# Gate totals and the row of token scales by transfers in the prefix steps of a hybrid decoder

## The edit

The totals are no longer products. The suffix sums are now made for each tile by itself; the first row of each (the sum over all 128 tokens of that tile) goes through Exp into one partition, is stored to a scratch tensor in DRAM, and read back with channels on partitions as `eglC`, a decay per tile. The state of C then takes two decays a step, one per tile, with the state products kept apart by tile. The row of token scales is, from step 1 on, `rstd` stored to DRAM token by token and read back to all partitions by a broadcasting transfer; step 0 keeps the product. SyncE issues the four transfers in the slots `diag`, `rstd_row`, `total` and `sums`, and waits there for what each needs.

```diff
@@ -1458,7 +1458,10 @@
         solved = solved.rearrange("p c n d -> p (c n) d")
         egl = sb("egl", [P, SPANS, TILES, 2])
         eye_d = sb("eye_d", [P, D])
-        SB, SC, eglC = sb("SB", [P, 2, D]), sb("SC", [P, 2, D]), sb("eglC", [P, 2])
+        SB, SC, eglC = sb("SB", [P, 2, D]), sb("SC", [P, 2, D]), sb("eglC", [P, TILES, 2])
+        total_row = ls[0:1, :, 0:BW]
+        scales_dram, totals_dram = (nc.dram_tensor(name, shape, F32, kind="Internal").ap() for name, shape in
+                                    (("scales", [2, TOKENS]), ("totals", [1, TILES * BW])))
 
...
@@ -1531,17 +1541,14 @@
 
 
         taken = { "F0": ("f_in", 1), "F1": ("f_in", 2),
-                 "I": ("vC_ready", 2), "AK": ("keys_in", 1), "AV": ("values_in", 2), "row": ("row_ready", 1),
-                 "suffix": ("kx_ready", 1), "total": ("eglC_ready", 1), "dsc": ("SC_ready", 2),
+                 "I": ("vC_ready", 2), "AK": ("keys_in", 1), "AV": ("values_in", 2),
+                 "suffix": ("kx_ready", 1), "dsc": ("SC_ready", 4),
                  "sums": ("egl_ready", 2), **{g: ("e_rows", n + 1) for n, g in enumerate(SAMPLE_GROUPS)}}
         bank_of, before, users, under_way = {}, {}, [[], []], {}
         for turn_no, (name, s, k) in enumerate(ORDER):
-            small = {"rstd_row": ("row",), "suffix": ("suffix",), "total": ("total",), "dsc": ("dsc",), "sums": ("sums",)}
+            small = {"suffix": ("suffix",), "dsc": ("dsc",), "sums": ("sums",)}
             begun = (name.split()[1],) if name.startswith("project") and k == 0 else small.get(name, ())
             for g in begun:
-                if (g, s) == ("row", 0):
-                    bank_of[g, s], before[g, s] = turned[:, 0, :], None
-                    continue
                 n = min(range(2), key=lambda n: (n in under_way.values(), users[n][-1][0] if users[n] else -1))
@@ -1677,13 +1684,55 @@
                 need(sp, "SC_ready", STEPS - 1)
                 sp.dma_start(io["state_c"], SC[:, :, :]).then_inc(stored, 16)
 
+            def row_out(s):
+
+                need(sp, "rstd_ready", s)
+                if s > 2:
+                    need(sp, "row_in", s - 3)
+                sp.dma_start(scales_dram[s % 2].rearrange("(t p) -> p t", p=P), rstd[:, s % 2, 0:TILES],
+                             allow_slow_non_contiguous=True)\
+                    .then_inc(S["row_out"][0], 16)
+
+            def row_in(s):
+
+                need(sp, "row_out", s - 1)
+                if s >= 2:
+                    need(sp, "kv_in", s - 2)
+                    if s - 2 >= KV_FROM:
+                        need(sp, "keys_in", s - 2 - KV_FROM)
+                sp.dma_start(rstd_row[:, s % 2, :], scales_dram[s % 2:s % 2 + 1, :].broadcast_to([P, TOKENS]))\
+                    .then_inc(S["row_in"][0], 16)
+
+            def totals_out(s):
+
+                need(sp, "total_in", s)
+                free(sp, "eglC_ready", s)
+                sp.dma_start(totals_dram.rearrange("o (t n) -> o t n", t=TILES), total_row).then_inc(S["totals_out"][0], 16)
+
+            def totals_in(s):
+
+                need(sp, "totals_out", s)
+                free(sp, "SC_ready", s)
+                sp.dma_start(eglC[:, :, :], totals_dram.rearrange("o (t a p) -> p (o t) a", t=TILES, a=2),
+                             allow_slow_non_contiguous=True).then_inc(S["eglC_ready"][0], 16)
+
             for name, s, k in ORDER:
                 if name == "C" and s == STEPS - 1 and k == STEP_SPANS - 1:
                     fetch_own()
+                if name == "diag" and s:
+                    row_out(s)
+                if name == "rstd_row" and s:
+                    row_in(s)
+                    if s == 1:
+                        fetch_rows(2)
+                if name == "total":
+                    totals_out(s)
+                if name == "sums":
+                    totals_in(s)
                 if name == "project E0" and k == 0:
                     sp.wait_ge(gates_out, 16 * (OWN_END - STEPS))
@@ -1761,11 +1810,10 @@
                 if k == KD - 1 and (g[0] == "F" or part == 1):
                     done(last, {"k": "kv_ps", "v": "kv_ps", "F": "f_ps", "I": "i_ps", "A": "att_ps"}[g[0]])
 
-            def row(s):
-
-                need(pe, "diag_ready", s)
-                bank_free(pe, "row", s)
-                done(mm(bank_of["row", s][:, 0:TOKENS], ones[:, :], diag, start=True, stop=True), "row_ps")
+            def first_row():
+
+                need(pe, "diag_ready", 0)
+                done(mm(turned[:, 0, 0:TOKENS], ones[:, :], diag, start=True, stop=True), "row_ps")
 
             def suffix_sums(s):
 
@@ -1774,35 +1822,25 @@
                     pe.wait_ge(masks_in, 16)
                 bank_free(pe, "suffix", s)
                 out = bank_of["suffix", s]
-                mm(out[:, BW:], suffix, ls[:, 1, 0:BW], start=True, stop=True)
-                mm(out[:, 0:BW], suffix, ls[:, 0, 0:BW], start=True, stop=False)
-                done(mm(out[:, 0:BW], ones[:, :], ls[:, 1, 0:BW], start=False, stop=True), "suffix_ps")
-
-            def total_sums(s):
-
-                need(pe, "ls_ready", s)
-                bank_free(pe, "total", s)
-                for pair in range(2):
-                    for t in range(TILES):
-                        last = mm(bank_of["total", s][:, pair:pair + 1], ls[:, t, pair * P:(pair + 1) * P], ones[:, 0:1],
-                                  start=(t == 0), stop=(t == TILES - 1))
-                done(last, "total_ps")
+                for t in range(TILES):
+                    last = mm(out[:, t * BW:(t + 1) * BW], suffix, ls[:, t, 0:BW], start=True, stop=True)
+                done(last, "suffix_ps")
 
             def hgrn_state(s):
                 need(pe, "kg_ready", s)
                 need(pe, "vC_ready", s)
                 bank_free(pe, "dsc", s)
-                for h in range(H):
-                    for t in range(TILES):
-                        cols = slice(h * D, (h + 1) * D)
-                        last = mm(bank_of["dsc", s][h % 2 * D:(h % 2 + 1) * D, h // 2 * D:(h // 2 + 1) * D], kg[:, t, cols], vC[:, t, cols],
-                                  start=(t == 0), stop=(t == TILES - 1))
+                for t in range(TILES):
+                    for h in range(H):
+                        cols, to = slice(h * D, (h + 1) * D), (t * 2 + h // 2) * D
+                        last = mm(bank_of["dsc", s][h % 2 * D:(h % 2 + 1) * D, to:to + D], kg[:, t, cols], vC[:, t, cols],
+                                  start=True, stop=True)
                 done(last, "dsc_ps")
 
             def turn(s):
 
                 need(pe, "kvc_ready", s)
-                need(pe, "row_ready", 0) if s == 0 else free(pe, "solved_ready", s)
+                need(pe, "first_row", 0) if s == 0 else free(pe, "solved_ready", s)
                 for t in range(TILES):
                     for n in range(4):
                         last = nc.tensor.transpose(turned[:, t, n * P:(n + 1) * P],
@@ -1963,9 +2005,9 @@
                 need(act, "lnx", s)
                 done(do(own, own, ACT.Exp, scale=-0.5), "rstd_ready")
 
-            def row(s):
-                need(act, "row_ps", s)
-                done(do(rstd_row[:, s % 2, :], bank_of["row", s][:, 0:TOKENS], ACT.Copy), "row_ready")
+            def first_row():
+                need(act, "row_ps", 0)
+                done(do(rstd_row[:, 0, :], turned[:, 0, 0:TOKENS], ACT.Copy), "first_row")
 
             def split(s, q):
                 ks = slice(2 * q, 2 * q + 2)
@@ -2024,10 +2066,12 @@
                 need(act, "lab_steps", s, 2)
                 done(do(lab[:, :, :], lab[:, :, :], ACT.Ln, bias=ones[:, 0:1]), "lab_steps")
 
+            def first_of_tiles(s):
+
+                need(act, "suffix_ps", s)
+                done(do(total_row, bank_of["suffix", s][0:1, :].rearrange("o (t n) -> o t n", t=TILES), ACT.Exp), "total_in")
+
             def kept_keys(s):
-                need(act, "total_ps", s)
-                free(act, "SC_ready", s)
-                done(do(eglC[:, :], bank_of["total", s][:, 0:2], ACT.Exp), "eglC_ready")
                 need(act, "kx_ready", s)
                 done(do(kg, kg, ACT.Exp), "kg_ready")
 
@@ -2141,13 +2187,10 @@
                 dve.wait_ge(w_high, LOW_UP_TO[-1] + k + 1)
                 stt(w_parts[1][:, k, W_ATT:], rows[:, k % 2, :], normw[:, k:k + 1], w_parts[0][:, k, W_ATT:], M, SUB)                    .then_inc(w_low, 1)
 
-            def diagonal(s):
-                need(dve, "rstd_ready", s)
-                free(dve, "row_ps", s)
-                if 2 <= s < STEPS + 2:
-                    need(dve, "decay_in", s - 2)
+            def first_diagonal():
+                need(dve, "rstd_ready", 0)
                 for t in range(TILES):
-                    done(ts(diag[:, t * P:(t + 1) * P], ident[:, :], rstd[:, s % 2, t:t + 1], None, M), "diag_ready")
```

(50 more changed lines are left out.)

## What the kernel has to compute

```python
def _rms(x, w):
    return x * lax.rsqrt(jnp.mean(x * x, axis=-1, keepdims=True) + NORM_EPS) * w

p = _rms(x, norm_w) @ w_in                    # all mixers' inputs
f = lbh + (1.0 - lbh) * jax.nn.sigmoid(fr)    # HGRN2; lbh is 0 for a single layer
log_f = jnp.log(f)
kh, vh = (1.0 - lbh) * jax.nn.sigmoid(-fr), heads(i)
# S_t = diag(f_t) S_(t-1) + k_t v_t^T; over a block of tokens:
#   S <- exp(sum of log_f) * S + sum_t (k_t * exp(sum of log_f after t)) v_t^T
```

## Where the time went without the edit

| What | Value |
| --- | --- |
| median of 3 runs | 1291.47 us (1289.93 to 1291.53) |
| profiled execution, span of its slowest core (6) | 1285.2 us |
| spans of the 8 cores | 1263.9 to 1285.2 us |
| TensorE busy, over the span | 1142.0 us (89%), 21906 matmuls |
| VectorE / ScalarE / GpSimd busy | 610.6 / 465.6 / 283.5 us |
| granted TensorE clock, mean of core 6 | 0.922 |
| DMA, hardware queue q1 | 73082 packets, 89.84 MB |
| first / last product for the row of scales (L1768) | starts at 29.4 / 757.1 us |
| first / last product for the totals (L1787) | starts at 57.8 / 693.8 us |

### One profiled run, no edit

How to read it: one execution, slowest core, us unless ns; L and a number is a source line. 1 busy time by engine, 2 the same in 40 slices (tenths; PEclk the granted TensorE clock), 3 DMA queues, 4 the chain that set the end, 5 groups by cost and what they waited for, 6 DMA issues and landing times. The chain is left out here.

```text
span 1285.2 us, 48351 instructions; the slowest of 8 cores (1263.9 to 1285.2 us)
## 1 busy us (share of the span) xinstructions
PE 1142.0 (89%) x21906; PEld 1016.2 (79%) x21906; DVE 610.6 (48%) x1343; ACT 465.6 (36%) x994; POOL 283.5 (22%) x302
## 2 busy tenths in 40 slices
PE   4899999999999999999999999589978566598877
PEld 4789889999999999999999999578866455467644
DVE  3655466545355352543535321053517627646545
ACT  4534543553433334333343311142235211515522
POOL 0244144324131240412314100001105112110110
PEclk8799999999999999999999999889987567599979
DMA  8513221311202212021121214374000000754641
GB/s 215 131 36 84 72 62 39 84 36 36 84 5 82 52 36 75 12 84 43 44 52 36 77 34 109 88 227 126 5 22 2 7 15 21 236 202 118 184 118 67
DMA packets 77094, 98.30 MB, mean 76 GB/s; under 512 B 13195, under 2 KB 64841, under 8 KB 76754
## 3 DMA queue, kind: packets, MB, share of 16 engines
q1 hardware_dynamic: 73082, 89.84, 24.4%
q0 software_dynamic: 2464, 4.99, 1.1%
q10 hardware_dynamic: 1344, 0.38, 0.1%
HBM read 80.28 MB, written 15.48 MB: 75 GB/s over the span
## 5 line engine op out<-in xcount | busy, mean ns | idle before, releaser
L1726 PE MATMUL p_pj<-p_x_high,p_w_high 128*128 128x256 f32 x672 | 202.6, 302 | 18.2 <-DVE p_w_low L2137 18.2
L1726 PE MATMUL p_pj<-p_w_high,p_x_high 128*128 128x256 f32 (+1 forms) x672 | 207.9, 309 | 2.1 <-DVE p_w_low L2137 2.0
L1726 PE MATMUL p_pj<-p_w_low,p_x_high 128*128 128x256 f32 (+1 forms) x672 | 191.4, 285 | 0.0
L1726 PE MATMUL p_pj<-p_w_high,p_x_low 128*128 128x256 f32 (+1 forms) x672 | 190.9, 284 | 0.0
L1726 PE MATMUL p_pj<-p_x_low,p_w_high 128*128 128x256 f32 x672 | 190.4, 283 | 0.0
L1726 PE MATMUL p_pj<-p_x_high,p_w_low 128*128 128x256 f32 x672 | 190.3, 283 | 0.0
L1726 PEld LDWEIGHTS p_pj<-p_x_high,p_w_high 128*128 128x128 f32 x672 | 128.4, 191 | 21.3 <-issue 18.3
L1726 PEld LDWEIGHTS p_pj<-p_w_high,p_x_high 128*128 128x128 f32 x672 | 128.1, 191 | 8.8 <-DVE p_w_low L2137 1.9
L1726 PEld LDWEIGHTS p_pj<-p_x_low,p_w_high 128*128 128x128 f32 x672 | 128.6, 191 | 0.6
L1726 PEld LDWEIGHTS p_pj<-p_w_low,p_x_high 128*128 128x128 f32 x672 | 128.3, 191 | 0.6
L1726 PEld LDWEIGHTS p_pj<-p_x_high,p_w_low 128*128 128x128 f32 x672 | 128.4, 191 | 0.0
(11 more groups left out here) (662 smaller groups left out, 2388.3 us busy)
## 6 DMA issues: line engine op xcount, KB each, us to landing
p_x_raw<-in_x_fm SPq DMA_DIRECT2D x32, 512.0 KB, 7.5
p_x_rows<-in_x_rows SPq DMA_DIRECT2D x16, 1024.0 KB
work<-in_w_in SPq DMA_DIRECT2D x6, 1024.0 KB, 8.8
work<-in_w_in SPq DMA_DIRECT2D x12, 512.0 KB, 8.9
att_rows<-p_rows SPq DMA_DIRECT2D x20, 256.0 KB, 4.1
wo<-in_w_out SPq DMA_DIRECT2D x6, 512.0 KB, 6.2
c_kT<-att_rows SPq DMA_DIRECT2D x10, 256.0 KB, 4.9
p_rows<-in_w_in SPq DMA_DIRECT2D x8, 256.0 KB, 9.0
```

The source lines that it names most:

```text
L1726: last = mm(out, lhs[a], rhs[b], start=start and n == 0, stop=stop and n == 2)
```

## On the chip

The edit cost 13.9% of the run time.

The changed kernel took 1471.72 us (1463.01 to 1479.94, 4 runs) beside 1290.7 us for the kernel before on the same chip: a ratio of 1.1392 (1.1325 to 1.1459), 181 us slower. The profiled execution of the changed kernel spans 1476.9 us on its slowest core (2).

The account below looks back on a forecast made before the run. TensorE was taken to bound the prefix steps: 13 x 1.35 + 15 x 0.40 = 23.6 us saved, less 1 us for a later fetch, plus about 1 us for fewer matmul changes, giving 1268 us, range 1261 to 1277.

Parts of the forecast that it names:

- TensorE bounds the prefix steps, and what leaves its queue shortens them: Between 100 and 770 us, work taken from TensorE's queue shortens each step by its own length, absent new waits; 1.75 us a step.
- 1.35 us in 13 steps for the totals and the suffix sums: TensorE's queue in prefix steps after step 0: totals 0.92 us plus the product of ones with the second tile's gates 0.43.
- 0.40 in 15 for the row: TensorE's queue: the product making the row of token scales held it 0.34 to 0.43 us, taken as 0.40 in 15 steps.
- The transfers have slack: Prefix steps: the row is first read 23.7 us after it is made, and the totals have several slots of the next step.
- The slower case, late fetches because SyncE waits in its queue, at 1310 us: Single-element transfers and SyncE's waits delay input fetches; TensorE waits some 3 us in 14 steps, 42 us; chance of slower 0.04.
- The totals as a free change on ScalarE and VectorE: Prefix steps: ScalarE's added Exp and VectorE's two more state updates lie beside the path, both engines having half their time free.
- The 1 us for a later first fetch of token rows: Fetch of token rows: a cost of 1 us counted against the 23.6 us saved, leaving 22.6 us less.
- the 1 us for fewer changes between kinds of matmul: TensorE in the prefix steps: about 1 us more saving called likely, on top of the 22.6 us.

## Review

### Why the prediction was wrong

The main cause: the new row of token scales begins with a store of 256 single 4-byte elements to addresses side by side in DRAM. For some 16 us behind the issue of such a store TensorE is held up in almost every step, for 3 to 12 us at a time, mostly in the middle of its work and with nothing to wait for: as far as the traces tell, because its next instructions come late. With that store alone added to a kernel that makes the row by a product, read by nothing and waited for only long after it is done, the time rose from 1306.46 to 1480.86 us; with the same elements written 512 bytes apart it was 1318.44, and with the same 1024 bytes in one piece 1312.22. The changed kernel took 1471.72 us, the one before 1290.7.

- **TensorE bounds the prefix steps, and what leaves its queue shortens them.** The forecast took out 1.35 us in 13 steps for the totals and the suffix sums and 0.40 in 15 for the row, 23.6 us together. TensorE's work did shrink, and in the steps with attention keys and values it shows where only the totals' half was changed: 54.2 us and not 55.0. But this is 0.8 us of the 1.35; 0.46 us of the rest is a wait of the suffix sums for VectorE's log gates. The 0.40 for the row were not measured apart. The sum of 23.6 us was never reached.
- **"The transfers have slack": they were priced at nothing but 1 us for a later fetch.** This is the step that failed. It was checked for the reader only: the row has 23.7 us until it is read, SyncE waits 15.1 for the store, and the row came late once only, when VectorE waited 13.4 us for it. What the transfer does to others while it is under way was not asked. The time that a store needs is not on the path here; what it takes from the other engines is: 174 us for 15 stores.
- **The slower case, late fetches because SyncE waits in its queue, at 1310 us.** It named the right transfers and the wrong victim. With the unread store SyncE had no wait for it in the steps, and the loss was the same; SyncE's largest wait in the changed kernel is still that for the old inputs to be read.
- **The totals as a free change on ScalarE and VectorE.** Wrong by some 32 us. With the row by product and the totals in the new form the kernel took 1306.46 us beside 1292.1, where 17.6 us less were forecast. Both engines are half idle, but the new Exp stands on ScalarE behind Tanh and a table load, VectorE's kept keys wait for it, and the SiLU products behind those hold TensorE's transposes for 2.6 us in 5 steps. With the SiLU products moved ahead the 13 steps went from 680.8 to 666.3 us (669.3 before the change), and the ratio to the kernel before from 1.0107 to 1.0015 (0.9975 to 1.0055): no loss, and no gain either. In both runs the profiled execution was also 12 to 13 us longer than that of the kernel before in the part behind the prefix steps, where the program is the same. That, and why the steps ahead of the attention keys and values do not shrink, was not settled.
- **The granted clock has no term in the forecast.** It was 1.00 in every stretch from 100 to 770 us before, and 0.90 over the same steps of the changed kernel. Stops are followed by matmuls at a lower pace: behind the one that ended at 807.67 us the granted clock is 0.50, the lower of its two levels (1.2 and 2.4 GHz), and the projections start 0.21 us apart, not 0.12, until 811.3. From step 0's copy of the solved keys to the last one, TensorE was idle for 139 us (9 before) and busy for 691 (660 before, with more matmuls), so a stop costs more than its own length.
- **Small terms.** The 1 us for a later first fetch of token rows was seen as one wait of ScalarE of 15.7 us; with the unread store, which leaves that fetch in its place, the copy of solved keys of step 0 came at 120.6 us (median of the cores), with the change at 125.6 and before it at 97.8, so the fetch can be no more than 5 us of that delay. No run shows the 1 us for fewer changes between kinds of matmul.

The parts add up: 174 us for the store (one run), and some 32 for the totals' half (14 lost and 17.6 not gained), are about 206 us; the forecast of 1268 was missed by 204.

How far the cause is shown: that the store does it, that it does so with its elements side by side and not 512 bytes apart, and that waits on it do not, comes from the runs. The three that decide it are one execution each, but they differ by over 160 us. That it is the supply of instructions is inferred, from three readings: stops inside a group of 64 matmuls with nothing to wait for; the late 16 KB pieces in the packet records, 16 of 114 over 2 us where the kernel before has none; and the place of the stops, 8 of 14 on one core, and 30 of 112 on all, at the same position in blocks of 256 instructions. It does not cover all of them: of the 104 us a core in which TensorE stood for over 3 us at a time, 14 were waits for VectorE, which had itself been held by something that the profile does not show. Where between the transfer engines and the memory the neighbours wait for each other, and from which distance on they don't, was not tried. (Trainium skill, "DMA: Bandwidth & Descriptors", section "Specifications": a transfer under 512 bytes makes the DMA engine read, modify and write. Every element is that small in both placements, and only side by side was it dear, 1480.86 against 1318.44 us; so the size of an element alone is not enough, and it matters where its neighbours lie.)

### What to carry to other kernels

A column over partitions that is stored to DRAM as single elements side by side is a risk to the whole core, not just to its reader: ask of a transfer what it does to the other queues and engines, a busy TensorE first, and test it by adding it unread. When TensorE stops for "issue" in the middle of a group of equal matmuls, look at what was issued to the transfer engines shortly ahead of it. When an operation is moved to an idle engine, look at what stands in front of it in that engine's order and who comes behind its reader.

### What the runs showed of the hardware that was not expected

- 256 elements of 4 bytes from 128 partitions, written side by side to DRAM: 15.1 us to completion in the mean (18.2 with the totals by product), while their packets are recorded within 0.5 us at 9 ns each and the DMA share of the 16 us behind the store is 0.02. The share and the packets show nothing of such a block; only the wait for its completion and the late instruction pieces do. With the elements 512 bytes apart the same store landed in 1.7 to 5.8 us.
- The other direction showed no such block: the load of 512 single elements from DRAM to 128 partitions landed in 2.1 to 7.0 us (median 2.9) in the changed kernel and in 2.1 to 3.7 (median 2.5) where the store was absent.
- The other engines are held too. In the changed kernel a subtraction of VectorE whose input was ready near 597.8 us ran at 608.95, with a wait put down to "remote", something that the profile does not find on the core. On the eight cores there were 37 such waits of over 3 us on VectorE, 43 us a core; with the unread store ScalarE had 53, 83 us a core. The kernel before, the one with the row by product, and the one with the elements 512 bytes apart had none in these steps.
- GpSimd went on in the same stall: while TensorE stood from 531.5 to 542.35 us, it began operations at 532.78 and 533.90.
